# SSD stage due earlier, y by 64-column tiles, gate in four steps

### What does this kernel compute?

```python
h = rms_norm(x, norm1); proj = h @ w_in              # 2048 -> 7264 columns
x = x + concat[A(h), B(h), C(h)] @ w_out             # 2048 x 2048
x = x + square(relu(rms_norm(x, norm2) @ w_up)) @ w_down

# C, for 16 heads of 64 in 4 groups, blocks of tokens in turn
xbc = silu(causal_dwconv(xbc)); xs, bs, cs = split(xbc)
decay_in = exp(segsum(dt * a))                       # masked: s <= t
y  = einsum(cb * decay_in, xs * dt)                  # cb = cs . bs, per group
y += einsum(cs, h_in) * exp(a_cs)                    # from the state before
y += d_skip * xs
g = y * silu(z)
out = g * rsqrt(mean(g * g over a group) + eps) * gate_norm
```

### Which lines change?

The z units move behind the xbc units, so the convolution's output is there two units sooner. The SSD steps are due from the end of unit 12, slot 107, one group every one and a half slots; the gate's sums, roots and products come per group, at slots up to 129. In y, each head has a matmul of its own with 64 weight columns and its own half of the output partitions, where a pair of heads shared 128 columns. The mask is added for the four heads of a group at once, and the head's own term goes into Exp as a bias. The product with silu(z) is done once per group over all tokens. Buffers move to suit. The small unit uses 96 weight columns instead of 128, and the rope of the unit before it waits until the unit after it ("apart").

```diff
--- before.py
+++ after.py
@@ -63,9 +63,8 @@
 
 PROJ = [("iq", COL_IQ, 0), ("iq", COL_IQ + UNIT, 1), ("small", COL_IK, 0), ("ak", COL_AK, 0), ("aq", COL_AQ, 0),
         ("av", COL_AV, 0), ("bq", COL_BQ, 0), ("bk", COL_BK, 0), ("bv", COL_BV, 0),
-        ("z", COL_Z, 0), ("z", COL_Z + UNIT, 1),
         ("xbc", COL_XBC, 0), ("xbc", COL_XBC + UNIT, 1), ("xbc", COL_XBC + 2 * UNIT, 2),
-        ("xbc", COL_XBC + 3 * UNIT, 3)]
+        ("xbc", COL_XBC + 3 * UNIT, 3), ("z", COL_Z, 0), ("z", COL_Z + UNIT, 1)]
 Q_OUT = len(PROJ)
 N_OUT = D_MODEL // UNIT
 
...
@@ -120,17 +120,17 @@
     for i, k in enumerate(("ab", "dt1", "dt2", "ad", "acs", "acst", "aend", "dend")):
         due[k] = due["b", "pv", 2] + 1 + i
 
-    at = SLOTS_PROJ + 3
+    at = CHUNKS * (Q_CONV + 1) + 3
     due["last"] = due["cb"] = at
     for t in range(3):
-        due["tile", t] = at + 5 * t
         for g in range(C_GROUPS):
-            due["y", t, g] = at + 5 * t + g + (t < 1)
-        due["so", t] = at + 5 * t + 5
-    due["gate"] = at + 17
-
-
-
+            due["y", t, g] = at + 2 + (3 * (C_GROUPS * t + g)) // 2
+        due["tile", t] = due["y", t, 0] - 1
+    for t in range(3):
+        due["so", t] = due["y", t, C_GROUPS - 1] + 1
+    for g in range(C_GROUPS):
+        due["gate", g] = due["y", 2, g] + 3
+        due["rms", g] = due["gate", g] + 1
     return due
 
 
@@ -307,14 +307,15 @@
     mixer = {"a": (AQ, AK, AV, KCa, VCa, PBa, PTa, [STGa[:, 0, :], STGa[:, 1, :]]),
              "b": (BQ, BK, BV, KCb, VCb, PBb, PTb, [stgb0, Uf[:, tail:tail + UNIT]])}
 
-    take = carve(Xf)
+    take = carve(Uf[:, 8 * TOK:16 * TOK])
     XD, XDD, BT = take([C_WIDTH]), take([C_WIDTH]), take([UNIT])
-    EX, MM = take([2, UNIT]), take([2, UNIT])
-    EB, CTS = take([2, UNIT]), take([2, UNIT])
-    ST, H0, SO = take([C_WIDTH]), take([8, P]), take([C_WIDTH])
-    YT = take([2, P])
-
-    SQZ = MIX[:, 0:2 * C_GROUPS, :]
+    take = carve(Uf[:, 24 * TOK:32 * TOK])
+    EX, EB = take([2, UNIT]), take([2, UNIT])
+    take = carve(MIX[:, 0:8, :].rearrange("p k t -> p (k t)"))
+    H0, SO = take([8, P]), take([C_WIDTH])
+    ST = TB[:, 0:C_WIDTH]
+
+    SQZ = Xf[:, 0:2 * C_GROUPS * TOK].rearrange("p (k t) -> p k t", t=TOK)
     GRMS = TB[:, 0:C_GROUPS * TOK].rearrange("p (g t) -> p g t", g=C_GROUPS)
     prow = sb("prow", [P, P])
     hrow = sb("hrow", [CTX * XB, P])
...
@@ -614,7 +615,7 @@
                     store_rows(l, 6 * i + 2 * t, X_ + "k", t, mixer[X_][7][t % 2], rows_out[t % 2])
                     store_rows(l, 6 * i + 2 * t + 1, X_ + "v", t, VTOK[:, t, :], v_out)
 
-            pool.wait_ge(x_free.sem, x_free.at(l, 1))
+            pool.wait_ge(x_mix.sem, x_mix.at(l, 2))
             apart(pool)
             pool.dma_start(H0, state_ssm[ds(l, 1), 0].rearrange("a (k h) p n -> (h p) (a k) n", h=2)).then_inc(st_in.sem, 16)
 
@@ -688,8 +689,8 @@
                     pe.wait_ge(low_free.sem, low_free.at(l, q))
                 for k in range(KC):
                     kt = KC * c + k
-                    hi, lo = whi[:, c % 4, k, 0:P], wlo[:, c, k, 0:P]
-                    out = G[:, 0, 0:TOK]
+                    hi, lo = whi[:, c % 4, k, 0:SMALL], wlo[:, c, k, 0:SMALL]
+                    out = G[0:SMALL, 0, 0:TOK]
                     xh, xl = X_parts[:, 0, kt, :], X_parts[:, 1, kt, :]
                     pe.matmul(out, hi, xh, start=(kt == 0), stop=False)
                     pe.matmul(out, hi, xl, start=False, stop=False)
...
@@ -917,15 +920,14 @@
                     key = ("bt", t)
                     transposes(l, key, [(mb(key)[0:n, b * P:(b + 1) * P], XC[:, 8 + b, at:at + n]) for b in range(4)])
 
-                def gate():
-
-                    for g in range(C_GROUPS):
-                        pe.wait_ge(gsq.sem, gsq.at(l, g + 1))
-                        key = ("gs", g)
-                        free_bank(pe, l, key)
-                        for b in range(2):
-                            mm = pe.matmul(mb(key)[:, 0:TOK], ones[:], SQZ[:, 2 * g + b, :], start=(b == 0), stop=(b == 1))
-                        done_filling(mm, key)
+                def gate(g):
+
+                    pe.wait_ge(gsq.sem, gsq.at(l, g + 1))
+                    key = ("gs", g)
+                    free_bank(pe, l, key)
+                    for b in range(2):
+                        mm = pe.matmul(mb(key)[:, 0:TOK], ones[:], SQZ[:, 2 * g + b, :], start=(b == 0), stop=(b == 1))
+                    done_filling(mm, key)
 
                 yield due["last"]
                 pe.wait_ge(last_in.sem, last_in.at(l, 4))
@@ -950,11 +952,16 @@
                     if t:
                         pe.wait_ge(cts_ready.sem, cts_ready.at(l, k + 1))
                     for p in range(2):
-                        f = (2 * g + p) * P
-                        out = mb(key)[:, 2 * p * n:2 * (p + 1) * n]
-                        mm = pe.matmul(out, XD[0:n, f:f + P], MM[0:n, k % 2, 2 * p * n:2 * (p + 1) * n], start=True, stop=(t == 0))
-                        if t:
-                            mm = pe.matmul(out, ST[:, f:f + P], CTS[:, k % 2, 2 * p * n:2 * (p + 1) * n], start=False, stop=True)
+                        for from_state in range(2 if t else 1):
+                            for half in range(2):
+                                j = 2 * p + half
+                                f = (HPG * g + j) * C_HD
+                                out = mb(key)[C_HD * half:C_HD * (half + 1), p * n:(p + 1) * n]
+                                cols = slice(j * n, (j + 1) * n)
+                                if from_state:
+                                    mm = pe.matmul(out, ST[:, f:f + C_HD], EB[:, k % 2, cols], start=False, stop=True)
+                                else:
+                                    mm = pe.matmul(out, XD[0:n, f:f + C_HD], EX[0:n, k % 2, cols], start=True, stop=(t == 0))
                     done_filling(mm, key)
                     key = ("st", t, g)
                     free_bank(pe, l, key)
...
@@ -1193,11 +1201,14 @@
 
                 def decays(t, g):
                     k, n = 4 * t + g, TILES[t][1]
-                    e_ = EX[0:n, k % 2, 0:HPG * n]
                     act.wait_ge(diff.sem, diff.at(l, k + 1))
                     if t:
                         drained(act.activation(EB[:, k % 2, 0:HPG * n], mb(("bc", t, g))[:, 0:HPG * n], ACT.Exp), ("bc", t, g))
-                    act.activation(e_, e_, ACT.Exp).then_inc(ex_ready.sem, 1)
+                    for j in range(HPG):
+                        h = HPG * g + j
+                        e_ = EX[0:n, k % 2, j * n:(j + 1) * n]
+                        ins = act.activation(e_, e_, ACT.Exp, bias=NACS[0:n, t, h:h + 1], scale=1.0)
+                    ins.then_inc(ex_ready.sem, 1)
 
                 def tile(t):
                     n = TILES[t][1]
@@ -1205,17 +1216,18 @@
                     drained(act.activation(BT[0:n, :], mb(("bt", t))[0:n, :], ACT.Copy), ("bt", t))
                     act.drain().then_inc(bt_ready.sem, 1)
 
-                def gate():
-
-                    act.wait_ge(gz.sem, gz.at(l, 1))
-                    for g in range(C_GROUPS):
-                        act.activation(SQZ[:, 2 * g:2 * g + 2, :], Z[:, 2 * g:2 * g + 2, :], ACT.Square).then_inc(gsq.sem, 1)
-                    for g in range(C_GROUPS):
-                        key = ("gs", g)
-                        filled(act, l, key)
-                        drained(act.activation(GRMS[:, g, :], mb(key)[:, 0:TOK], ACT.Sqrt, scale=1.0 / (C_WIDTH // C_GROUPS),
-                                               bias=eps[:, 0:1]), key)
-                        act.drain().then_inc(grms.sem, 1)
+                def gate_square(g):
+                    if g == 0:
+                        act.wait_ge(x_free.sem, x_free.at(l, 1))
+                    act.wait_ge(gz.sem, gz.at(l, g + 1))
+                    act.activation(SQZ[:, 2 * g:2 * g + 2, :], Z[:, 2 * g:2 * g + 2, :], ACT.Square).then_inc(gsq.sem, 1)
+
+                def gate_root(g):
+                    key = ("gs", g)
+                    filled(act, l, key)
+                    drained(act.activation(GRMS[:, g, :], mb(key)[:, 0:TOK], ACT.Sqrt, scale=1.0 / (C_WIDTH // C_GROUPS),
+                                           bias=eps[:, 0:1]), key)
+                    act.drain().then_inc(grms.sem, 1)
 
                 decays(0, 0)
                 tile(0)
@@ -1237,8 +1249,11 @@
                     if t < 2:
                         yield due["tile", t + 1]
                         tile(t + 1)
-                yield due["gate"]
-                gate()
+                for g in range(C_GROUPS):
+                    yield due["gate", g] - 1
+                    gate_square(g)
+                    yield due["gate", g]
+                    gate_root(g)
 
             def conv_newest_tap(half):
 
...
@@ -1464,9 +1479,11 @@
                 else:
 
                     xr = conv_rows()
+                    if half == 0:
```

(101 more changed lines are left out.)

### What does the profiler show before the change?

How to read it: one execution, slowest core, us unless ns; L and a number is a source line. 1 busy time by engine, 2 the same in 40 slices (tenths; PEclk the granted TensorE clock), 3 DMA queues, 4 the chain that set the end, 5 groups by cost and what they waited for, 6 DMA issues and landing times.

```text
span 3182.1 us, 52698 instructions
## 1 busy us (share of the span) xinstructions
PE 3111.2 (98%) x20829; PEld 3055.1 (96%) x20829; DVE 1721.0 (54%) x2264; ACT 1115.8 (35%) x1296; POOL 99.9 (3%) x108
## 2 busy tenths in 40 slices
PE   8999999899999999999999999998999999999998
PEld 8899998799999999999999999987999999999998
DVE  5674567774444444444566645587644443444454
ACT  3343543233333233333323435432332332333333
POOL 1000000010000000000110000000100000000001
PEclk9999999899999999999999999998999999999999
DMA  7444443144444444444443443422444444444442
GB/s 211 143 153 132 134 146 107 60 146 139 151 149 149 152 146 151 148 148 151 147 136 118 160 141 123 157 87 81 139 147 152 147 150 150 147 151 147 150 149 95
DMA packets 234964, 444.41 MB, mean 140 GB/s; under 512 B 23216, under 2 KB 23664, under 8 KB 234848
## 3 DMA queue, kind: packets, MB, share of 16 engines
q1 hardware_dynamic: 229424, 426.37, 41.9%
q0 software_dynamic: 5424, 16.43, 1.7%
HBM read 430.94 MB, written 12.85 MB: 139 GB/s over the span
## 4 chain that ended last, share of the span: by engine, by line
PE 67%; issue 28%; DVE 3%; DVEq 1%; ACT 1%; POOLq 0%; DMA 0%; SPq 0%; ACTq 0%
PE G L675 20%; PE G L677 20%; PE G L676 20%; PE M L712 1%; PE M L955 1%; PE M L849 1%; PE M L903 1%; DVE raw_parts L1341 1%; PE M L957 0%; POOLq L535 0%; PE M L794 0%; PE M L775 0%; DVE X L1756 0%; PE M L703 0%; DMA U<-in_x_sample 0%
## 5 line engine op out<-in xcount | busy, mean ns | idle before, releaser
L1341 DVE TENSOR_TENSOR raw_parts<-raw,whi 128x1024 fp32r<-128x1024 f32 (+1 forms) x816 | 977.2, 1207 | 1085.5 <-ACT whi L1072 1071.7
L1072 ACT ACTIVATE whi<-raw 128x1024 fp32r<-128x1024 f32 (+1 forms) x816 | 851.5, 1045 | 1437.9 <-PE G L677 1401.7
L675 PE MATMUL G<-X_parts,whi 128*128 128x320 f32 x3840 | 1200.5, 313 | 7.8 <-DVE TB L1855 3.8
L677 PE MATMUL G<-X_parts,raw_parts 128*128 128x320 f32 x3840 | 1189.2, 310 | 0.0
L676 PE MATMUL G<-X_parts,whi 128*128 128x320 f32 x3840 | 1188.9, 310 | 0.0
L675 PE MATMUL G<-U_parts,whi 128*128 128x320 f32 x2560 | 798.6, 312 | 11.2 <-DVE U_parts L1532 11.1
L676 PE MATMUL G<-U_parts,whi 128*128 128x320 f32 x2560 | 793.7, 310 | 0.0
L677 PE MATMUL G<-U_parts,raw_parts 128*128 128x320 f32 x2560 | 793.3, 310 | 0.0
L675 PEld LDWEIGHTS G<-X_parts,whi 128*128 128x128 f32 x3840 | 723.4, 188 | 14.9 <-DVE raw_parts L1341 4.5
L676 PEld LDWEIGHTS G<-X_parts,whi 128*128 128x128 f32 x3840 | 723.6, 188 | 0.4
L677 PEld LDWEIGHTS G<-X_parts,raw_parts 128*128 128x128 f32 x3840 | 723.3, 188 | 0.0
(11 more groups left out here) (265 smaller groups left out, 1315.4 us busy)
## 6 DMA issues: line engine op xcount, KB each, us to landing
raw<-in_w_up SPq DMA_DIRECT2D x256, 512.0 KB, 3.6
raw<-in_w_down SPq DMA_DIRECT2D x256, 512.0 KB, 3.6
raw<-in_w_in SPq DMA_DIRECT2D x224, 512.0 KB, 3.4
raw<-in_w_out SPq DMA_DIRECT2D x64, 512.0 KB, 3.6
U<-in_x_prompt SPq DMA_DIRECT2D x8, 256.0 KB, 7.3
out_y_prompt<-U SPq DMA_DIRECT2D x8, 256.0 KB, 2.2
bias_ext<-XC POOLq DMA_DIRECT2D x2, 768.0 KB, 5.4
raw<-in_w_in SPq DMA_DIRECT2D x16, 80.0 KB, 2.0
```

The costliest lines, as they stand in the source:

```text
L675: pe.matmul(out, hi, xh, start=(i == 0 and k == 0), stop=False)
L677: mm = pe.matmul(out, lo, xh, start=False, stop=(c == part[1] - 1 and k == KC - 1))
L1072: act.activation(whi[:, c % 4, :, cols], raw[:, c, :, cols], ACT.Copy).then_inc(high_done.sem, 1)
L1341: dve.tensor_tensor(wlo[:, c, :, cols], raw[:, c, :, cols], whi[:, c % 4, :, cols].bitcast(F32), ALU.subtract)\
```

### How fast was the old version?

| | |
|---|---|
| time, median of 3 runs | 3183.55 us (3177.87 to 3183.78) |
| the profiled execution | 3184.23 us, span 3182.1 us |
| PE (TensorE) busy | 3111.2 us, 98% |
| PEld (its weight loads) | 3055.1 us, 96% |
| DVE (VectorE) busy | 1721.0 us, 54% |
| ACT (ScalarE) busy | 1115.8 us, 35% |
| POOL busy | 99.9 us, 3% |
| mean granted TensorE clock | 0.985 |

### What happened to the run time?

The kernel now needs 1.2% less time.

The kernel takes 3145.82 us (median of four runs, 3142.24 to 3147.65) against 3183.66 us before in the same comparison. The ratio is 0.9883, with a 95% interval of 0.9866 to 0.9900: about 38 us faster. The profiled execution has a span of 3145.5 us, 36.6 us less than before, at a mean granted clock of 0.988.

The account below looks back on a forecast made before the run. TensorE, busy for 98% of the span, was taken as the bound. From 3183.6 us the forecast took 46 (SSD stage and gate), 10 (small unit) and 8 (y matmuls), giving about 3120 us, range 3093 to 3148.

Parts of the forecast that it names:

- The early order: SSD stage and gate, both layers: three quarters of TensorE's 31 us idle and missing-clock time come back, 46 us.
- the quarter that would stay: SSD stage and gate: the rest of the 31 us stays, as VectorE must work beside full-rate weight splits.
- The small unit: TensorE's idle and slow-clock time in this unit goes once the rope moves away: about 5 us per layer, 10 in all.
- The y matmuls: Mixer's y, 29.4 and 19.7 us busy: 8 us gained, about half of what two 64-column tiles side by side could bring.
- Fewer VectorE instructions, longer ScalarE chain: Mixer groups: one mask sum, no separate gating product, off TensorE's path; four biased exponentials lengthen ScalarE's chain; no gain counted.
- The way to the other side: Mask sum, exponentials, product, y miss their slot by 3 us in 24 groups: 72 us added, about 3190 us; slower: 0.04.

### Why was the prediction right in direction and too large in size?

The forecast was 3120 us (range 3093 to 3148); measured were 3145.8 us. TensorE was named as the bound, and that holds: it is busy for 98% of the span in both. The main cause of the 38 us is two parts of the change in the SSD and gate stage: y by 64-column tiles that run side by side, and the early order. With both put back the kernel took 3175.9 us, so they carry 30 of the 38 us. Alone, y on pairs of heads (with two more VectorE instructions per group) cost 12.8 us (3158.7) and the old order 12.3 us (3158.1); by the ratios to the kernel before, each is about 16 us. The figures per stage below are of the traces, over the stretch from slot 104 to slot 140 in both layers where nothing else is said; the slow-clock excess is half of the time at clock 0.50.

- **The early order: forecast 46 us, less than half of it came.** The step that failed is that three quarters of the idle and slow-clock time of the SSD stage would come back, with the gate hidden by slot 129. In the traces idle time fell by 11.9 us and the slow-clock excess by 7.8 us, 19.7 of the 57.0 us that were there (the forecast had doubled the 31 us of layer 0). Not all of that is the order's: with the old order put back alone, 12.4 us of it returned. The gate's steps were due at slots 124 to 128, but each engine's mixer steps run in one fixed order, and the gate's stand behind the state transposes due at 126. So they came in a burst: in layer 0 slots 126 and 127 took 20.4 us, and TensorE waited behind two reciprocals of 2.15 and 2.06 us and an operand. With the same work due one and a half slots apart behind the transposes, slots 126 and 127 took 8.9 us, the kernel 3122.3 us, and 38.7 of the 57.0 us were back. So the burst was the main part of the gain missing from the forecast. I read the due table and not the order of the steps behind it. The reason given for the quarter that would stay, that VectorE must work beside full-rate splits, does not explain what stayed: VectorE does the same work in the spread version, where idle time was 4.4 and 4.0 us instead of 11.9 and 10.3. Whether it explains the 18.3 us of idle and slow-clock time that stay even there was not tried.
- **The small unit: forecast 10 us, 4.0 us in the traces of the two kernels and none seen in the time.** The step that failed is that the unit's idle time would vanish with the rope moved away. It moved: in layer 0 the unit ran 5 us faster, and then TensorE stood still for 3.7 us before the next unit. It waited for VectorE to read the small unit's bank, which VectorE did only behind the split of the next unit's second chunk, and that chunk's transfer had just landed, with the DMA share at 1.04 and 394 GB/s between 88 and 94 us. The share had been 0.55 and 159 GB/s there. Over slots 16 to 26 of both layers idle time fell from 10.5 to 6.5 us. With the small unit as before, one run took 3144.4 us. In the five other kernels measured that keep the new small unit, this stretch was 5.8 to 7.6 us shorter than before, mostly as the slow clock lasted less.
- **The y matmuls: forecast 8 us, too small as a term.** The forecast called 8 us about half of what two tiles side by side could bring; half of the 49.1 us that y was busy is about 25, and half of that about 12. Two tiles side by side took y from 17.4 to 10.7 us per layer, 13.6 us over both layers with the second one's 17.6. With the same 64-column matmuls forced onto one column tile (the odd heads' results left out), y was 19.8 us per layer (11.8 and 8.0 by line), so the two tiles give 1.85 times the rate. The Trainium skill, page "TensorEngine Tiling (Array Packing)", section "Key Properties", has it that different tiles run in parallel; this trace agrees. In the kernel's time the one-tile version cost 6.7 us by the medians, or 11 by the ratios, for 18 us more of matmul, since 7.2 us of idle time and 2.6 us of slow-clock excess went away at once.
- **Fewer VectorE instructions, longer ScalarE chain:** named as off the path. The mask sum, the biased exponentials, the gate's product, its four steps and the small unit together are what is left when order and y are put back: 0.17% against the kernel before, about 5 us. How these 5 us divide wasn't tried.
- **The way to the other side**, a chain that misses its slot by 3 us in each group, didn't come: over layer 0's stage the waits that the profile names sum to 12 us, most of them at the gate.

The terms of the forecast, 46, 10 and 8, stand against 19.7, 4.0 and 13.6 in the traces. That the time lies in the range, 2 us inside its end, is luck: y brought 5.6 us more than its term, which covered a part of the miss in the schedule. With y at 8 us, and counted one for one, the time would have been about 3151 us, an estimate, and outside.

### What carries over to other kernels?

Where steps of several parts share one ordered queue, a step's due time is the latest of all in front of it; check the order before counting on an early slot, and spread long VectorE steps so that the reading of TensorE's banks is never behind more than one. When a unit is made shorter, look at what comes behind it: here the next unit's transfers and the late reading of the short unit's bank took back most of what the unit gained in layer 0. Matmuls with 64 output rows are worth putting on both halves of the output partitions in alternation, and that can bring the kernel less than the shortened time: here 18 us more of matmul on one tile cost it 7 to 11 us.

### What did the runs show of the hardware?

Two float32 matmuls of 64 weight columns on different column tiles share most of their time: 10.7 us per layer against 19.8 us on one tile. The Trainium skill, page "TensorE: Matmul & The Clock Gate", section "Why this matters for your kernels", gives 2.38 times for three tiles of 32 output rows; here two tiles of 64 gave 1.85.

Behind y the state product (L968) starts 0.32 us after the last y piece begins and 0.22 us is what such a piece takes (493.71 to 494.03, against 493.49 to 493.71), so going back from 64-column tiles to the full array costs about 0.1 us per group; on one tile the same gap is there (495.40 to 495.71), and with y on pairs it is not (497.76 to 498.19 is 0.43 us, and 497.32 to 497.76 is 0.44). The Trainium skill, page "TensorEngine Tiling (Array Packing)", section "Key Properties", has it that a change of tiling mode drains TensorE, and this gap agrees. The state product itself went from 4.5 to 5.3 us per layer by line, another 0.07 us per group.

The granted clock adds its own scatter: with the small unit as before, the slow-clock excess of layer 0's SSD stage was 1.6 us, against 7.0 in the kernel after, with the same code in that stage. These 5.4 us are more than the 1.5 us that the small unit's change had gained in that layer.
